# Two weight panels of a decoder layer loaded as 120 rows and 8 rows

**Profile.** The page is one execution under the profiler, slowest core; times in us unless marked ns, Lnnn a source line. Parts: engine busy times, 40 slices in busy tenths (PEclk is TensorE's granted clock), DMA queues, the critical chain, the costliest instruction groups (busy, mean ns, idle before and its releaser), DMA issues.

```text
span 575.8 us, 6152 instructions; the slowest of 8 cores (568.7 to 575.8 us)
## 1 busy us (share of the span) xinstructions
PE 473.1 (82%) x2614; PEld 240.2 (42%) x2614; DVE 108.6 (19%) x214; ACT 104.4 (18%) x227; POOL 63.6 (11%) x78
## 2 busy tenths in 40 slices
PE   2999999999999979999999675867757568666565
PEld 1777775354345344444444131312314344333333
DVE  3599825235300051000000000000000000000001
ACT  5465614253212211210011001000000010000000
POOL 2467830011000030000000000000000000000000
PEclk9999999999999989999999999999999999999999
DMA  8999999999999999999999999999999999999981
GB/s 232 336 332 348 290 351 340 346 345 340 349 324 340 340 344 344 326 337 339 341 346 348 336 334 335 344 343 343 345 332 339 332 345 340 345 335 341 338 289 56
DMA packets 27821, 188.73 MB, mean 328 GB/s; under 512 B 3294, under 2 KB 3343, under 8 KB 6546
## 3 DMA queue, kind: packets, MB, share of 16 engines
q1 hardware_dynamic: 27164, 186.73, 95.5%
q10 hardware_dynamic: 630, 1.61, 1.1%
HBM read 187.78 MB, written 0.54 MB: 327 GB/s over the span
## 4 chain that ended last, share of the span: by engine, by line
DMA 48%; PE 44%; DVE 5%; ACT 1%; issue 1%; SPq 0%; POOL 0%; DVEq 0%
DMA raw<-w_stream 46%; PE bank L418 42%; DMA raw<-w_first 1%; DVE ang L861 1%; DVE low L869 1%; DVE x_lo L861 1%; PE bank L1313 0%; PE bank L1360 0%; DVE own_x L900 0%; PE bank L1230 0%; ACT sp L692 0%; DVE kk L861 0%; POOL sp L550 0%; SPq L467 0%; ACT sq L582 0%
## 5 line engine op out<-in xcount | busy, mean ns | idle before, releaser
L418 PE MATMUL bank<-raw,x_g 128*64 128x512 f32 x704 | 162.6, 603 | 40.5 <-DMA raw<-w_stream 36.3
L418 PE MATMUL bank<-raw,hid 128*64 128x256 f32 x704 | 86.9, 390 | 42.3 <-DMA raw<-w_stream 42.3
L418 PEld LDWEIGHTS bank<-raw,x_g 128*64 128x64 f32 x704 | 47.7, 138 | 145.7 <-issue 92.9
L418 PEld LDWEIGHTS bank<-raw,hid 128*64 128x64 f32 x704 | 49.6, 138 | 78.6 <-DMA raw<-w_stream 41.4
L1112 DVE TENSOR_TENSOR gu<-bank,r_ffn 128x512 f32<-128x512 f32 x11 | 7.6, 692 | 208.6 <-PE bank L418 208.6
L418 PE MATMUL bank<-high,x_hi 128*128 128x512 f32 (+1 forms) x80 | 31.0, 388 | 11.6 <-DVE low L869 11.6
L557 POOL TENSOR_TENSOR hid<-gu,act_h 128x256 f32<-128x256 f32 x11 | 8.0, 726 | 220.9 <-ACT act_h L807 220.9
L418 PE MATMUL bank<-low,x_hi 128*128 128x512 f32 (+1 forms) x80 | 30.3, 379 | 0.0
L418 PE MATMUL bank<-high,x_lo 128*128 128x512 f32 (+1 forms) x80 | 30.1, 376 | 0.0
L418 PE MATMUL bank<-raw,mix 128*64 128x512 f32 x128 | 29.5, 599 | 0.5 <-ACT mix L582 0.5
L582 ACT ACTIVATE g_rows<-bank 128x512 f32<-128x512 f32 x11 | 6.6, 597 | 103.5 <-PE bank L418 103.5
(11 more groups left out here) (215 smaller groups left out, 437.4 us busy)
## 6 DMA issues: line engine op xcount, KB each, us to landing
raw<-w_stream SPq DMA_DIRECT2D x166, 1024.0 KB, 32.1
raw<-w_first SPq DMA_DIRECT2D x7, 832.0 KB, 23.1
x_raw<-x_t SPq DMA_DIRECT2D x7, 512.0 KB, 22.2
raw<-w_stream SPq DMA_DIRECT2D x2, 512.0 KB, 28.7
sp<-band_row ACTq DMA_DIRECT2D x2, 496.0 KB, 13.2
raw<-w_first SPq DMA_DIRECT2D x2, 416.0 KB, 8.3
x_raw<-x_t SPq DMA_DIRECT2D x2, 256.0 KB, 7.2
matrices<-matrices SPq DMA_DIRECT2D x1, 288.0 KB, 15.7
```

Source lines behind the costliest of these rows:

```text
L418: return nc.tensor.matmul(out_, lhs, rhs, start=first, stop=last)
```

**Starting point.**

| | us |
|---|---|
| median of the timed runs | 574.45 |
| profiled execution | 577.61 |
| its span, slowest core (core 2) | 575.8 |
| spans of the eight cores | 568.7 to 575.8 |
| PE busy in the span | 473.1 (82%) |
| DMA queue of the weights, share of 16 engines | 95.5% |

**Reference program.**

```python
h = rms_norm(x, g_mix_pre)
c_q, c_kv, k_r, sq, sk, sv = jnp.split(h @ w_in, split_idx, axis=-1)
q = rms_norm(c_q, g_cq) @ w_uq                  # latent attention, 8 heads
kv = rms_norm(c_kv, g_ckv) @ w_ukv
out_a = mla_attention(q, k_a, v_a)
out_b = swa_attention(sq, sk, sv, sinks, rel_bias)   # window 128, 16 heads
x = x + rms_norm(jnp.concatenate([out_a, out_b], -1) @ w_o, g_mix_post)
h = rms_norm(x, g_ffn_pre)
ff = (jax.nn.silu(h @ w_gate) * (h @ w_up)) @ w_down     # 2048 -> 5632 -> 2048
x = x + rms_norm(ff, g_ffn_post)
```

**Change tried.** Panels 20 and 50 of the 88 gate and up panels are loaded by two DMAs, rows 0 to 119 and rows 120 to 127. The first counts on the slot's semaphore as before, the second on a new one, `apart_in`, and `product` waits for both. To have a semaphore for it, several events that had their own now share one (`ones_laid` goes into `ones_made`, `pos_spread` and `band_mm` into `spread`, `qr_folded` into `q_folded`, `x1_turned` and `gain_spread` into `rows_spread`), with the counts of their waits raised to suit.

```diff
+APART = tuple(N_GU + i for i in (20, 50))
+APART_ROWS = 120
...
+        apart_in = sem("apart_in")
...
                 elif is_first(n):
                     sync.dma_start(raw[PLACE[n]][:, 0:2 * W1_COLS], w_first[(n - n // 5) // 2]
                                    ).then_inc(w_in[PLACE[n]], 16)
+                elif n in APART:
+                    for rows, landed in ((slice(0, APART_ROWS), w_in[PLACE[n]]), (slice(APART_ROWS, P), apart_in)):
+                        sync.dma_start(raw[PLACE[n]][rows, :], w_stream[stream_no(n), rows, :]).then_inc(landed, 16)
                 else:
                     sync.dma_start(raw[PLACE[n]][:, :], w_stream[stream_no(n)]).then_inc(w_in[PLACE[n]], 16)
...
             def product(n, dst, st, k0, first, last):
 
                 pe.wait_ge(w_in[PLACE[n]], 16 * landings(n))
+                if n in APART:
+                    pe.wait_ge(apart_in, 16 * (APART.index(n) + 1))
...
-            fold(bank[2], q_rows[2], 4).then_inc(E["qr_folded"], 1)
+            fold(bank[2], q_rows[2], 4).then_inc(E["q_folded"], 1)
...
-            act.wait_ge(E["qr_folded"], 1)
+            act.wait_ge(E["q_folded"], 2)
```

More of the change, by code:

```diff
@@ L377, in build @@
         E = {name: sem(name) for name in " ".join((
-            "x_taken x_low own_ready x_kept x_summed ones_made band_mm band_made angle_made sines",
-            "cos_made own_in_turn ones_laid pos_made pos_spread pos_taken",
+            "x_taken x_low own_ready x_kept x_summed ones_made spread band_made angle_made sines",
+            "cos_made own_in_turn pos_made pos_taken",
             "ms_mm roots col_roots col_norm diag_made row_mm row_taken",
@@ L391, in build @@
             "q_taken q_folded qn_made own_gained",
-            "qr_folded qr_taken qr_rotated qr_roped qr_made",
+            "qr_taken qr_rotated qr_roped qr_made",
             "peak expd turned",
@@ L402, in build @@
             "g_copied u_copied gu_folded gu_scaled silu_done hid_made",
-            "x1_turned x1_rowed gain_spread gain_made y_squared y_gained y_summed y_mean y_root y_made")).split()}
+            "rows_spread x1_rowed gain_made y_squared y_gained y_summed y_mean y_root y_made")).split()}
         def y_group(g):
@@ L507, in _ @@
             pool.wait_ge(E["ones_made"], 1)
[L508 to L511, removed]
+            nc.gpsimd.memset(ones_row[:, :], 1.0).then_inc(E["ones_made"], 1)
+            pool.wait_ge(E["ones_made"], 2)
+            nc.gpsimd.memset(ones, 1.0).then_inc(E["ones_made"], 1)
+            pool.wait_ge(E["ones_made"], 3)
             nc.gpsimd.memset(rel_rows[NUM_BUCKETS:NUM_BUCKETS + 1, :], 1.0).then_inc(E["ones_made"], 1)
-            pool.wait_ge(E["ones_made"], 2)
+            pool.wait_ge(E["ones_made"], 4)
             for k in range(KD):
@@ L833, in _ @@
                     if g == 1 and i == 5:
-                        act.wait_ge(E["x1_turned"], 1)
+                        act.wait_ge(E["rows_spread"], 1)
                         for b in range(2):
@@ L905, in _ @@
                 if k == 2:
-                    dve.wait_ge(E["pos_spread"], 1)
+                    dve.wait_ge(E["spread"], 1)
                     ts(ang[:, :], bank[7][:, :], small[:, INV_FREQ:INV_FREQ + 1], None,
@@ L914, in _ @@
                 if k == 3:
-                    dve.wait_ge(E["band_mm"], 1)
+                    dve.wait_ge(E["spread"], 2)
                     nc.vector.tensor_copy(band[:, :], bank[7][0:S_HEADS, 0:BAND]).then_inc(E["band_made"], 1)
@@ L1130, in _ @@
                     if g == 1 and i == 6:
-                        dve.wait_ge(E["gain_spread"], 1)
+                        dve.wait_ge(E["rows_spread"], 2)
                         for b in range(2):
@@ L1190, in _ @@
                 if k == 0:
-                    pe.wait_ge(E["ones_laid"], 1)
+                    pe.wait_ge(E["ones_made"], 2)
                     pe.wait_ge(E["pos_made"], 1)
-                    mm(bank[7][:, :], ones_row[:, :], pos_f[:, :], True, True).then_inc(E["pos_spread"], 1)
+                    mm(bank[7][:, :], ones_row[:, :], pos_f[:, :], True, True).then_inc(E["spread"], 1)
                 if k == 2:
@@ L1198, in _ @@
                     pe.wait_ge(rel_ready, 32)
-                    pe.wait_ge(E["ones_made"], 2)
+                    pe.wait_ge(E["ones_made"], 4)
                     mm(bank[7][0:S_HEADS, 0:BAND], rel_rows[:, :], bucket_sel[:, :], True, True
-                       ).then_inc(E["band_mm"], 1)
+                       ).then_inc(E["spread"], 1)
                 if k == 3:
@@ L1212, in _ @@
             pe.wait_ge(matrices_ready, 16)
-            pe.wait_ge(E["ones_laid"], 2)
+            pe.wait_ge(E["ones_made"], 3)
             pe.wait_ge(E["x_summed"], KD - 1)
@@ L1505, in _ @@
                                               x1[:, 4 * q + 2 * h + b, :], ident, True, True)
-                        last.then_inc(E["x1_turned"], 1)
+                        last.then_inc(E["rows_spread"], 1)
                     if g == 1 and i == 5:
@@ L1511, in _ @@
                                       gain_two[:, 512 * b:512 * b + 512], True, True)
-                        last.then_inc(E["gain_spread"], 1)
+                        last.then_inc(E["rows_spread"], 1)
                     if g and i == 4:
```

**Effect.** New time over old: 1.0079, so slower.

| | before | after |
|---|---|---|
| median of all timed runs, us | 574.97 | 588.24 |
| ratio after to before | 1 | 1.0079, 95% interval 1.0043 to 1.0115 |
| profiled execution, us | 577.61 | 579.9 |
| its span, slowest core, us | 575.8 (core 2) | 578.0 (core 7) |
| mean of the eight cores' spans, us | 570.7 | 574.3 |

Some executions take 3 to 5% longer (three of the six of after, two of the six of before), which lifts the medians, so every ratio in this document leaves them out. The ratio puts the changed kernel at about 579.5 us, 2.5 to 6.6 us slower.

A forecast was written before the change was run, and what follows sets the result against it. The prediction took the weight stream's slowest DMA engine to set the end. Relieving it moves the end to the next engine, 2 us earlier, less up to 0.8 us: a gain of 1 to 2 us, 572.8 us, range 570.0 to 575.2.

The forecast's parts named there:

- that rows cost the same whichever of them a DMA takes: In the weight stream, every 8 KB row was priced at about 0.39 us, at 21 GB/s an engine.
- The sum: Over the two split panels, one engine is relieved of 16 rows, 6.2 us; eight others get 0.8 us more.
- that relieving one engine brings the end forward: At the stream's end, if the relieved engine is the late one, a gain of 1 to 2 us.
- That the next to last engine ends some 2 us ahead of the last: From about 564 us one engine works alone; the next to last was put some 2 us before it.
- the slowness of engines 7 and 15: Cited from the skill's table of pitfalls: these DMA engines are usually slower; no row named the late engine.
- 0.8 us for a late engine with two extra rows: At the stream's end, the late engine takes an extra row twice; the kernel ends 0.8 us later, near 575.2 us.
- about 580 us if only eight engines carried the 120 rows: At the split panels, 120 rows over only eight engines give those 16 more rows; about 580 us.

**Why the prediction was wrong.**

The prediction was 1 to 2 us faster, 572.8 us with a range up to 575.2 us. The change made the kernel slower by a ratio of 1.0079 (1.0043 to 1.0115), about 579.5 us.

- **Main cause: while the DMA of rows 0 to 119 passes, the rows of the engines take nearly twice as long.** On core 7 the median 8 KB row went from 0.309 us to 0.57 and 0.59 us, and not one of the 496 rows of two such stretches took under 0.32 us, where two in three do otherwise. The stream fell from about 340 GB/s to 229 and 216 GB/s in its worst 5 us, with all sixteen DMA engines busy. With the 120 rows alone, the eight others left out, the kernel lost the same (ratio 1.0083, interval 1.0057 to 1.0109). Of the time that the dips cost, a part was made good at up to 388 GB/s, and 2.9 us of lateness were left at the last panel as a mean of the cores.
- **The step that failed first: that rows cost the same whichever of them a DMA takes.** The sum priced the change by shares: about 0.39 us a row, 16 rows fewer on one engine, two more on eight others. By the same way of counting, 8 KB at a sixteenth of the rate, a row takes 0.61 us at 216 GB/s, and all engines pay it. The sum had no term for which rows of a panel go together in a DMA. That term is the result. Four panels loaded by two DMAs of 64 adjacent rows each took 1.94% more (1.69 to 2.19); with the same DMAs of even and odd rows they took 0.12% more (-0.1 to 0.34), no measurable loss.
- **The step that failed second: that relieving one engine brings the end forward.** The gain needed the relieved engine to be the late one, and no row named it. In the last DMA of the weights the first engine now finishes 4.9 us ahead of the ninth, where it was 1.9 us ahead, and 6.2 us ahead with the 120 rows alone; in the four kernels that split panels by rows into parts that sixteen engines share equally it is 1.7 to 2.7 us ahead, and 3.8 with the two panels cut by columns. So an engine that already was in time seems to be the one relieved, which is read from these sizes, as the records don't name the engine. The last engine is no less late: 5.0 us behind the ninth, where it was 4.3. That the next to last engine ends some 2 us ahead of the last was misread too: on the slowest core of before the DMA share is 0.07 and then 0.06 from 564 to 568 us, one engine alone for some 4 us. The last two signals there come at 564.48 and 568.43 us; as a mean of the eight cores the gap is 1.4 us. The Trainium skill, "DMA: Bandwidth & Descriptors", in "Latency and other measured facts", puts the slowness of engines 7 and 15 that the prediction mentions down, as a best guess, to DMAs that GpSimd issues; the weights here are issued by SyncE, and no run here shows which engines are slow.
- **What held.** The weights set the end before and after; the end is again one engine alone (a DMA share of 0.06). Fifteen engines carried the 120 rows, as the sum had it: of the sixteen signals that tell of the landing of such a DMA, one came at once and fifteen with the data. Another DMA, another wait and shared events cost nothing that can be measured: with the two panels cut by columns the ratio was 1.001 (0.9989 to 1.003).
- **The two cases named against the forecast.** One was 0.8 us for a late engine with two extra rows. The last engine does lag 0.8 us more, but that this is the price of two rows isn't shown: with the 120 rows alone and with the cut by columns, where no engine gets an extra row, it is 6.0 and 5.8 us behind the ninth. The other, about 580 us if only eight engines carried the 120 rows, had nearly the time by luck: fifteen carried them, and the two panels cut into rows 0 to 63 and 64 to 127, which sixteen engines share equally, cost no less (ratio 1.0135, 1.0075 to 1.0195).

The kernel before held a sign of this. At 57 us ScalarE issues two DMAs into rows 0 to 63 and 64 to 127 of another tile (`sp<-band_row`, 496 KB each), which land at 65 to 72 us on core 0. There the weights' median 8 KB row takes 0.48 to 0.63 us in each us from 62 to 70 us, and the stream dips and catches up as in the changed kernel:

```profile
65.00:70.00 5.00, 5.00 (x25) 3.68 (x22) 3.94 (x7) 2.13 (x5) 4.78 (x6) 1.00 1.00 234
70.00:75.00 5.00, 5.00 (x27) 4.25 (x27) 2.22 (x2) 0.85 (x2) 4.78 (x6) 1.00 0.99 387
```

These DMAs also read overlapping rows of a small tensor, so by themselves they don't prove that the row blocks are to blame.

Why adjacent rows disturb the engines is argued, not shown. A row at nearly twice 0.309 us would fit two engines that share a place of writing which one alone can fill. But each run that changed the rows written in SBUF changed the rows read from HBM with them, so none tells on which side the trouble lies. The Trainium skill, "SBUF — State Buffer", in "Door 1: The DMA port swizzle", says that DMA bandwidth depends on how many of the 16 SBUF ports the partitions reach, and its table gives rows 0 to 63 half of them; the runs with adjacent and with even and odd halves agree (1.94% and 0.12% more). By that section's map of ports rows 0 to 119 reach all 16 ports, so reach alone doesn't account for the change itself (0.57 us a row); there the way in which the rows are dealt to the engines would have to come in, and no run here separates that. The Trainium skill, "DMA: Bandwidth & Descriptors", in "Why a DMA increments its semaphore by 16 and not by 1", lets a DMA use the largest number of engines up to 16 that divides its rows, which is fifteen for 120; the fifteen signals with the data agree with it.

**What to carry to other kernels.**

When a kernel lives on its DMA stream, price a change of a DMA's shape by the time of a row while it passes, not by bytes and shares alone: two misshaped loads among some 180 cost 0.8%, and each of them slowed the other loads in flight as well. Look first whether the trace already holds a DMA of that shape, and what the stream did beside it. If a panel must come in parts, cut it by columns over all 128 rows, or by even and odd rows; here neither cost anything that can be measured, and adjacent row blocks (120, 64, and by the profile 112) did. Before relieving "the late engine", find out which one it is.

**What was not expected of the hardware.**

- All engines busy is not all engines at their rate: at 310 to 315 us, with a DMA share of 1.04, the core moved 216 GB/s instead of about 340.
- The stream can go above its usual rate: 380 to 388 GB/s behind a dip, when most rows take their least time. At 225 to 229 us the median is 0.313 us and four in five rows take 0.32 us or less; at 200 to 210 us the median is 0.309 us, but one row in five takes 0.44 us or more.
- A dip can reach TensorE's clock. On core 7 of the changed kernel PE was busy 5.32 of 10 us at 310 to 320 us for want of weights, and at 320 to 325 us, busy throughout, it was granted 0.50, the 1.2 GHz level. Five of the eight cores have such a stretch beginning at 314 to 320 us; core 1, busy 4.81 of 10 us at 305 to 315 us, has none. In the kernel before no core has one there; core 2 was granted 1.00, with 9.66 of 10 us busy ahead of it:

```profile
320.00:325.00 5.00, 3.01 (x14) 0.71 (x10) 0.00 (x0) 0.90 (x2) 0.73 (x1) 1.00 0.98 339
```
